# Five modulation products moved later in TensorE's order, and part of two expert pieces loaded ahead of the expert loop

**Profiler page.** One profiled execution on the slowest core, in us unless ns is written; L12 is line 12 of the kernel. 1 busy time (PEld: TensorE's weight loads), 2 busy tenths in 40 slices (PEclk: granted clock), 3 DMA queues, 4 the chain that ended last, 5 costly groups with the idle time before them and its releaser, 6 DMA issues.

```text
span 1209.4 us, 17152 instructions
## 1 busy us (share of the span) xinstructions
PE 1144.5 (95%) x7196; PEld 464.2 (38%) x7196; DVE 332.1 (27%) x686; ACT 211.7 (18%) x380; POOL 47.3 (4%) x81
## 2 busy tenths in 40 slices
PE   4989989889999999999999999999999999999986
PEld 2435578755333333333333333333333333333332
DVE  2204787744221111122112211112211121111113
ACT  2112274412111111111111111111111111111102
POOL 1310200000000000000000000000000000000000
PEclk9999999999999999999999999999999999999999
DMA  9998200499999999999999999999999999999995
GB/s 366 364 404 332 76 2 13 163 402 381 399 432 430 429 431 430 430 431 432 429 432 432 429 432 432 429 433 431 433 429 432 432 429 432 430 430 432 429 431 216
DMA packets 47925, 459.02 MB, mean 380 GB/s; under 512 B 5508, under 2 KB 7724, under 8 KB 20992
## 3 DMA queue, kind: packets, MB, share of 16 engines
q1 hardware_dynamic: 44928, 452.51, 88.8%
q0 software_dynamic: 2752, 5.67, 1.4%
q10 hardware_dynamic: 192, 0.08, 0.0%
HBM read 456.76 MB, written 1.47 MB: 379 GB/s over the span
## 4 chain that ended last, share of the span: by engine, by line
PE 78%; DMA 12%; DVE 5%; SPq 2%; issue 2%; ACT 1%; another core or an unknown queue 0%; DVEq 0%; ACTq 0%
PE bank L1378 30%; PE bank L1401 16%; DMA ring<-in_moe_w_gu_dram 8%; PE bank L714 5%; PE bank L1332 4%; DMA ring<-in_w_mod_dram 4%; PE bank L1316 4%; PE bank L1352 2%; PE bank L1427 2%; PE bank L1125 2%; PE bank L1324 2%; SPq L426 2%; DVE const_sb L2491 2%; PE bank L1437 1%; PE bank L702 1%
## 5 line engine op out<-in xcount | busy, mean ns | idle before, releaser
L1378 PE MATMUL bank<-ring,proj 128*64 128x512 f32 x960 | 212.4, 593 | 5.6 <-DMA ring<-in_moe_w_gu_dram 5.6
L2425 DVE TENSOR_SCALAR const_sb<-bank 128x512 f32<-128x512 f32 x32 | 22.1, 692 | 416.6 <-PE bank L1378 391.6
L1378 PEld LDWEIGHTS bank<-ring,proj 128*64 128x64 f32 x960 | 68.1, 137 | 145.3 <-issue 131.4
L1843 ACT ACTIVATE const_sb<-const_sb 128x512 f32<-128x512 f32 x32 | 20.2, 630 | 563.8 <-DVE const_sb L2425 563.8
L1401 PE MATMUL bank<-param_sb,const_sb 128*64 128x512 f32 x480 | 109.6, 598 | 4.5 <-DVE const_sb L2491 4.5
L1401 PE MATMUL bank<-ring,const_sb 128*64 128x512 f32 x480 | 109.6, 598 | 4.5 <-DVE const_sb L2491 4.5
L2438 DVE TENSOR_TENSOR x_res<-bank,x_res 128x512 f32<-128x512 f32 x64 | 41.2, 685 | 243.7 <-PE bank L1401 231.3
L1378 PE MATMUL bank<-proj 128*64 128x512 f32 x480 | 108.1, 592 | 0.0
L714 PE MATMUL bank<-ring,param_sb 128*128 128x512 f32 (+1 forms) x192 | 83.1, 588 | 1.3 <-ACT param_sb L1710 1.3
L1332 PE MATMUL bank<-x_res,const_sb 64*128 64x512 f32 x256 | 63.6, 615 | 0.9 <-DVE x_res L2438 0.9
L1316 PE MATMUL bank<-h_nat,const_sb 128*64 128x512 f32 x256 | 60.6, 593 | 0.3 <-DVE const_sb L2332 0.2
(11 more groups left out here) (393 smaller groups left out, 1018.8 us busy)
## 6 DMA issues: line engine op xcount, KB each, us to landing
ring<-in_moe_w_gu_dram SPq DMA_DIRECT2D x64, 2048.0 KB, 36.4
proj<-in_moe_w_gu_dram SPq DMA_DIRECT2D x32, 2048.0 KB, 34.3
ring<-in_moe_w_down_dram SPq DMA_DIRECT2D x32, 2048.0 KB, 32.9
param_sb<-in_moe_w_down_dram SPq DMA_DIRECT2D x31, 2048.0 KB, 33.5
spare<-in_moe_w_gu_dram SPq DMA_DIRECT2D x16, 2048.0 KB, 32.0
const_sb<-in_moe_w_gu_dram SPq DMA_DIRECT2D x16, 2048.0 KB, 33.6
ring<-in_w_mod_dram SPq DMA_DIRECT2D x7, 2048.0 KB, 13.2
ring<-in_w_mod_dram SPq DMA_DIRECT2D x6, 1024.0 KB, 13.3
```

The costliest lines, as they stand in the source:

```text
L1378: mm = pe.matmul(b[CAP * half:CAP * half + CAP, :], xT[:, k % 4, k // 4, :], w[:, 2048 * kc + o + 512 * half:2048 * kc + o + 512 * half + ...
L1843: A(moe["sig"], moe["glu"], ACT.Sigmoid, scale=ALPHA).then_inc(sem("sig_sb"), 1)
```

**Old kernel.**

- median of 3 runs: 1209.46 us (1208.44 to 1211.34)
- profiled execution: 1211.16 us, span 1209.4 us
- TensorE matmuls busy: 1144.5 us (95%), 7196 of them
- VectorE / ScalarE busy: 332.1 us (27%) / 211.7 us (18%)
- DMA: 459.02 MB, 380 GB/s over the span
- granted clock, mean: 0.996

**Reference program.**

```python
def layer(x, mod, p, lb, cache):
    shift1, scale1, gate1, shift2, scale2, gate2 = jnp.split(mod[:, None, :], 6, axis=-1)   # mod = silu(c) @ w_mod + b_mod
    h = rms_norm(x, p['norm_mix_g']) * (1.0 + scale1) + shift1
    mix, new_cache = token_mixers(h, p, lb, cache)      # h @ w_in, then attention | RWKV-7 | HGRN2
    x = x + gate1 * (mix @ p['w_out'])
    h = rms_norm(x, p['norm_ffn_g']) * (1.0 + scale2) + shift2
    x = x + gate2 * moe(h.reshape(B * T, D), p).reshape(B, T, D)
    ...
```

**Patch.** Every modulation product and its load stays; their places in TensorE's order change, and the copies, bank jobs and VectorE steps that belong to them move with them. Piece `mod` 7 goes into `spare` in place of `ring` slot 4. Two tiles of the mixers are partly free early: columns 0 to 1279 of `proj` after the prompt's attention, and columns 0 to 1791 of `ring` slot 2, where the small tiles of `keep` are now laid out first. Into these go the first columns of pieces 1 and 4 of expert 0 (0.66 and 0.92 MB); the rest of each piece is loaded where the whole one was.

```diff
-         ("mod", 5, 4, ("mod", 8)), ("in", 6, 0, ("proj", 3)), ("mod", 6, 5, ("mod", 9)), ("mod", 7, 4, ("mod", 10)),
+         ("mod", 5, 4, ("mod", 8)), ("in", 6, 0, ("proj", 3)), ("mod", 6, 5, ("mod", 9)), ("mod", 7, SPARE, ("proj", 4)),
...
+        LEAD = {1: RV, 4: 1792}
...
-            return 16 * (lap + 1) + (16 * FRONT_ROUNDS[ring_of[slot]] if slot in ring_of else 0)
+            return 16 * (lap + 1 + (slot in LEAD)) + (16 * FRONT_ROUNDS[ring_of[slot]] if slot in ring_of else 0)
...
+            def first_columns(j, slot):
+                sp.dma_start(home[slot][:, 0:LEAD[slot]], expert_rows(0, j)[:, 0:LEAD[slot]]).then_inc(home_full[slot], 16)
+
+            def last_columns(j, slot):
+                sp.dma_start(home[slot][:, LEAD[slot]:], expert_rows(0, j)[:, LEAD[slot]:]).then_inc(home_full[slot], 16)
...
             expert_load(0, 0, 0)
+            first_columns(4, 4)
             sp.wait_ge(sem("rows_out"), 64)
+            sp.wait_ge(sem("cache_out"), 32)
+            after(sp, "at_o", 0)
+            first_columns(1, 1)
             sp.wait_ge(sem("state_out"), 16)
...
-            expert_load(0, 1, 1)
+            last_columns(1, 1)
...
-            expert_load(0, 4, 4)
+            last_columns(4, 4)
...
             project(1, 1, 4)
+            project(2, 0)
             modulation(0)
-            project(2, 0)
-            modulation(1)
             project(2, 1)
             project(3, 0)
+            modulation(1)
+            rw_lora(0)
             modulation(2)
-            rw_lora(0)
-            modulation(3)
             project(3, 1)
             rw_lora(1)
+            rw_gates(0)
+            project(4, 0)
+            modulation(3)
+            modulation(4)
             pe.wait_ge(sem("mod_sb"), 3)
             transposes(("shT",), [mod_sb[:, 1, P * c:P * (c + 1)] for c in range(4)])
-            rw_gates(0)
-            modulation(4)
-            project(4, 0)
+            rw_gates(1)
+            project(4, 1)
+            router_rows()
             modulation(5)
-            rw_gates(1)
-            router_rows()
-            project(4, 1)
-            modulation(6)
             rw_sums(0)
             project(5, 0)
-            modulation(7)
+            modulation(6)
             rw_turn(0)
             project(5, 1)
+            modulation(7)
             at_heads(0)
```

More of the change, by code:

```diff
@@ L166, in psum_jobs @@
     jobs += [("proj", 0, 0), ("proj", 0, 1), ("proj", 1, 0), ("proj", 1, 1), ("modT", 1), ("proj", 2, 0), ("proj", 2, 1)]
-    jobs += [("proj", 3, 0), ("rw_loraT", 0), ("proj", 3, 1), ("rw_loraT", 1), ("shT",), ("rw_wa", 0, 0), ("rw_wa", 0, 1), ("rw_g", 0)]
-    jobs += [("proj", 4, 0), ("rw_wa", 1, 0), ("rw_wa", 1, 1), ("rw_g", 1), ("shW",), ("proj", 4, 1)] + halves(0)
+    jobs += [("proj", 3, 0), ("rw_loraT", 0), ("proj", 3, 1), ("rw_loraT", 1), ("rw_wa", 0, 0), ("rw_wa", 0, 1), ("rw_g", 0)]
+    jobs += [("proj", 4, 0), ("shT",), ("rw_wa", 1, 0), ("rw_wa", 1, 1), ("rw_g", 1), ("proj", 4, 1), ("shW",)] + halves(0)
     jobs += [("proj", 5, 0)] + turned(0) + [("proj", 5, 1)] + heads(0) + pairs(0)
@@ L253, in build @@
                                  ("U", 2560), ("inter", 512), ("attD", 512), ("attO", 256), ("st", 256)])
-        keep = carve(slots(2, 4), [("w2", 256), ("a2", 256), ("g2", 256), ("ck", P), ("cv", P), ("rw_st", 512), ("hg_st", 256),
-                                   ("c_silu", 256), ("s0", 256), ("loraT", 768), ("kk", 512), ("g", 512), ("sa", 2048),
+        keep = carve(slots(2, 4), [("w2", 256), ("a2", 256), ("g2", 256), ("c_silu", 256), ("loraT", 768), ("ck", P), ("cv", P),
+                                   ("rw_st", 512), ("hg_st", 256), ("s0", 256), ("kk", 512), ("g", 512), ("sa", 2048),
                                    ("TL", 2048)])
@@ L1727, in _ @@
             rw_lora(1)
+            rw_gates(0)
+            project(4)
             b = take(act, "shT")
             done(A(early["modT"], b[:, :], ACT.Copy), "shT")
-            rw_gates(0)
-            project(4)
             rw_gates(1)
@@ L2228, in _ @@
             dve.wait_ge(sem("param_in"), 16 * 11)
-            add_mod(1)
             project(3)
             rw_bias(0)
+            rw_gates(0)
+            add_mod(1)
             rw_bias(1)
             bounds()
+            project(4)
             b = take(dve, "shW")
@@ L2237, in _ @@
             done(dve.nop(), "shW")
-            project(4)
-            rw_gates(0)
             rw_rows(0)
+            dve.wait_ge(sem("mod_used"), 10)
+            heads = at_heads_norm(0)
+            rw_turn(0)
+            at_heads(0, heads)
+            project(5)
             add_mod(2)
@@ L2245, in _ @@
                 op0=ALU.add, op1=ALU.mult).then_inc(sem("gain_rows"), 1)
[L2246 to L2249, removed]
             rw_pairs(0)
```

**Estimate beforehand.** TensorE's order was taken to bound the kernel up to the loop, and the unbroken stream of loads at 431 GB/s in it. The sum was 1209.5 - 4.3 + 0.5 = 1205.7 us, range 1202.8 to 1209.3 us.

**Outcome.** Change in run time: -0.27%.

| | before | after |
|---|---|---|
| median | 1210.25 us (9 runs, 1208.44 to 1212.19) | 1206.45 us (9 runs, 1204.70 to 1210.07) |
| ratio | 1 | 0.9973, 95% interval 0.996 to 0.9985 |

The change made the kernel faster by 0.27%, about 3.3 us by the ratio and 3.8 us by the medians. The profiled execution of the changed kernel took 1210.07 us (span 1208.4 us), 3.6 us more than its median, so its later stages must not be read as typical; a second profile of it stands in the first experiment. Each kernel has one profile unless said otherwise, so differences of 1 to 2 us between two profiles are weaker evidence than the medians.

A forecast was written before the change was run, and what follows sets the result against it.

The forecast's parts named there:

- its term: Front part: the reordering gives TensorE projections during waits for modulation pieces, so the mixers start about 4.3 us earlier.
- all of that should go: Front part: TensorE's waits for modulation pieces, 3.1 + 1.2 = 4.3 us, were to vanish entirely.
- each piece would land before its product: Front part: modulation pieces released later should still be loaded before their matmuls, despite a DMA pause of a few us.
- The 0.5 us set aside for new waits on VectorE: 0.5 us taken off the gain for small new waits where VectorE's order changed.
- nearly nothing: Ahead of the loop: expected gain from the columns loaded ahead, 1.57 MB or 3.65 us at 431 GB/s.
- the DMA engines run dry ahead of the loop anyway: Share 0.61 between 295 and 300 us, waiting for the router's issue; a shorter backlog only makes that pause longer.
- No matmul was added: Whole kernel: the change adds or removes no matmul.
- the loop is unchanged at 431 GB/s: Expert loop: DMA engines never idle at 431 GB/s; TensorE waits for loaded pieces after about 1000 us.
- the chain of the mixers keeps its waits: Mixers: their own waits for VectorE stay, 4.9 us of them on one line.
- the time follows the moment at which the unbroken stream of loads begins: Loop: the stream's start sets the end, and it begins earlier by what TensorE gains, not by 3.65 us more.
- The pause in the loads around 80 us: Front part: later pieces are released later, so the DMA engines pause for a few us.
- The strongest way to the other side: Longer load pause, late modulation 3 to 5 and projection 5: 4 to 6 us new waits, 1211 us; slower 0.08.

The follow-up runs named there:

- the first experiment: The changed kernel measured and profiled again with no edit, against the kernel before: 1206.84 us against 1209.95 us, ratio 0.9971.

**Why the time was right and two of its steps were not.**

The forecast was 3.8 us less, and 3.3 to 3.8 us less were measured (3.1 by the medians of a second measurement). That the sum came out is in part luck: the reordering brought less than its term, and the columns loaded ahead, put at nothing, brought the rest.

**The main cause, foreseen but sized too high: TensorE gets projections to do in place of waiting for modulation weights.** On one chip the kernel before took 1209.95 us, with the reordering alone 1208.92, with the columns alone 1209.43 and with both 1206.84. So the reordering brought 1.0 us without the columns and 2.6 us with them, the columns 0.5 and 2.1 us; each ratio to before is known to about 1.3 us to either side, so how much comes only from the two together is open. Before, TensorE waited 3.1 + 1.2 = 4.3 us for them, and the mixers' first wait for ScalarE was reached at 156.10 us; after the change at 152.88 to 154.22 us in two profiles, and at 152.87 us with the reordering alone; up to 1 us of this lead can be an earlier first matmul in these profiles. That a wait in the front part moves the whole time is shown by one further step: with the load of modulation piece 4 put ahead of projection piece 5, the point came at 149.00 us, 3.9 us earlier again, and the kernel took 1203.41 us against 1206.84 us for the change. No later engine absorbed it. Of the lead in the profiles 1.6 us were lost again before the router, as the granted clock fell to its lower level (1.2 GHz) behind a wait of 2.6 us for VectorE in eight of ten profiles, and not in the profile of the kernel before.

**Wrong step: "all of that should go", as each piece would land before its product.** Piece 4 did not. It is issued only after modulation product 2 (82.4 us), behind piece 3 and projection piece 5, and three loads of 2 MB took until 99.5 us, 17 us or about 370 GB/s. TensorE was ready for it at 96.7 us. At the rate of the expert loop (431 GB/s) the three loads would have taken 14.6 us and landed at 97.0 us, by this estimate 0.3 us late; but right after the pause the engines moved 306 GB/s between 80 and 85 us. So a new wait of 2.8 to 3.2 us stood against the 4.3 us, and the front part's net gain was 1.9 to 3.2 us. The 0.5 us set aside for new waits on VectorE were 0.2 us. In one profile the clock also fell to its lower level after that wait, and the next 16 matmuls took 3.03 us in place of 1.92.

**Wrong step: the columns loaded ahead bring "nearly nothing".** The reason given, that the DMA engines run dry ahead of the loop anyway, is what the profiles show (share 0.61 between 295 and 300 us before, 0.33 with the columns alone). But the change took 1206.84 us and the reordering alone 1208.92 us (ratios to before 0.9971 and 0.9989), and with modulation piece 4 ahead in the queue the kernel with the columns was at 0.9944 and the one without them at 0.9958 of before. Only on top of the old order could no gain be told (0.9995, interval 0.9985 to 1.0006). Three pairs give 0.05 to 0.18%, 0.6 to 2.1 us; that they help, by something like 1.5 to 2 us on top of the new order, is likely. The fault in the step is that dry DMA engines ahead of the loop speak only of when the loop's loads start; they say nothing of what full queues do to TensorE before that, though whether the columns help by that way is open (below).

**What I had not looked at: a stop of TensorE between 248 and 257 us that no semaphore explains.** The profile before shows it as 1.84 and 1.41 us of waiting put down to "issue", among mixer matmuls of 0.2 us each, just when the output projection's weights and the first expert pieces are loading. It is a wait for instructions whose packets share the DMA engines with the weights: in all eight profiles with the first stop TensorE goes on 1.35 to 1.6 us after the end of one instruction packet, and that packet starts 5.8 to 7.3 us behind the one ahead of it, against 3.4 to 3.6 us where the stop is missing. With two loads of 1.4 and 2.1 MB held back by 14 and 11 us, and every byte kept, both stops vanished and the router's loads were issued 60.1 us after a fixed point in the mixers; with nothing held it was 63.0 us, and without the columns 63.9 us. The whole time did not gain by it (1205.06 us, against 1203.41 us with nothing held), since the held bytes had to be loaded later. With 4.1 MB never loaded the stretch was 61.0 us and the kernel took 1200.77 us, against 1205.33 us with whole pieces. The Trainium skill, "Runtime: NRT & Kernel Launch", section "Instruction fetch mechanics", says that the sequencer fetches its next page of 16 KiB over a DMA queue of its own and calls the cost "mostly hidden"; packets of 0.02 MB in a queue named "instruction" agree. In the expert loop the cost is hidden here too (no wait put down to "issue" at a DMA share of 1.01, among matmuls of 0.6 us each); in the mixers, among the short ones, it is not where weights fill the engines. The Trainium skill, "DMA: Bandwidth & Descriptors", section "Issuing engines are not separate DMA queues", says that transfers started by ScalarE, SyncE or GpSimd run on the same 16 DMA engines and interleave; this fits an instruction packet that starts 6.1 us behind the last one among weights and 3.4 us behind it without them.

The columns take 0.66 MB out of the queue right ahead of this place. In the two profiles with new order and columns, nothing held back, where the clock held, the second stop was 0.6 us in place of 1.41 us before. In the two profiles of the new order without columns the second stop did not come, but the granted clock fell after the first. So the link from the columns to the shorter stop is plausible and not shown; that full queues cause the stop is shown. The traces have one more difference: the last packet of weights starts 893.2 to 894.1 us behind the router's issue in the four profiles with the columns and nothing held, and 894.5 to 896.1 us in the three without them, with 382.3 to 382.6 MB to load in either case. What makes this difference stays open.

**Right steps.** No matmul was added; the loop is unchanged at 431 GB/s; the chain of the mixers keeps its waits (4.9 us for VectorE on one line in both); the time follows the moment at which the unbroken stream of loads begins, as long as the engines run dry ahead of it. The pause in the loads around 80 us came (DMA share 0.85 between 80 and 85 us). The strongest way to the other side, late modulation pieces, was a real danger: one such wait of about 3 us came, against the 4 to 6 us that would have turned the result.

**What to carry to other kernels.**

A product moved later frees its tile later, so the loads behind it move too: before such a move, count from each release through the whole queue to the landing, at the rate of that stage and not of the fastest one, and put the load that is needed first ahead in the queue. An idle engine in the profile with no semaphore behind it, among many small instructions and beside a saturated DMA queue, can be a wait for code: see whether it goes on right behind a packet of the instruction queue, and whether that packet is late. Not every such wait is one for a full queue: one of 1.1 us in the mixers is in all ten profiles with the DMA engines nearly idle. Holding large loads back for a few us took the stop away here, but no run gained time by it, as the queue then no longer ran dry before the next stage. And a pause ahead of a stage shows that fewer bytes do not start the stage earlier; it does not show that fewer bytes are worth nothing.

**What the runs showed of the hardware that was not expected.**

- TensorE stood still for 1.7 to 2.3 us at one place in seven kernels with the DMA engines at a share of 0.84 to 1.08 in the 5 us that hold the packet before it, and not at all in the two kernels where the share was 0.41 and 0.04.
- An instruction packet took about 0.9 us at this place whether the engines were full or idle; what grew was the time until it started, from 3.4 to 3.6 us behind the packet ahead of it to 5.8 to 7.3 us.
- After such a stop, or after a wait of 2.6 us for VectorE, the clock fell to 1.2 GHz in some runs and stayed at 2.4 GHz in others of the same code: the sweep of 32 matmuls behind the first stop took 1.97 us in one profile of the changed kernel and 1.15 us in the other. Behind the wait for VectorE it fell in eight profiles of ten, and the 64 matmuls there took 2.7 to 3.7 us in place of 2.1. This, and a first matmul that came between 7.9 and 9.7 us, may be much of the spread of 1 to 7 us between runs of one kernel.
